# Keys and queries kept grouped by residue of the dilation, sorted where the projection is read

**Profile.** How to read it: one execution, slowest core, us unless ns; L and a number is a source line. 1 busy time by engine, 2 the same in 40 slices (tenths; PEclk the granted TensorE clock), 3 DMA queues, 4 the chain that set the end, 5 groups by cost and what they waited for, 6 DMA issues and landing times.

```text
span 1165.2 us, 24826 instructions; the slowest of 8 cores (1153.5 to 1165.2 us)
## 1 busy us (share of the span) xinstructions
PE 1038.2 (89%) x7432; PEld 525.4 (45%) x7432; DVE 725.9 (62%) x1223; ACT 680.3 (58%) x892; POOL 534.3 (46%) x621
## 2 busy tenths in 40 slices
PE   4889999898897979999989977669999999999982
PEld 1456454445454444645556442224444444444430
DVE  1454477677556858667956555646566667786454
ACT  1216567687756758777434466846776666762221
POOL 5336445355333434444746643403343544556654
PEclk9899999899989999999999997979999999999997
DMA  9997352444323353324354346875974666464622
GB/s 152 205 204 162 79 112 79 90 125 109 76 62 81 85 110 118 96 75 101 109 137 145 96 71 99 126 129 102 223 125 77 115 130 118 106 127 121 140 80 106
DMA packets 88880, 134.13 MB, mean 115 GB/s; under 512 B 15024, under 2 KB 40880, under 8 KB 88752
## 3 DMA queue, kind: packets, MB, share of 16 engines
q0 software_dynamic: 36880, 60.11, 33.2%
q1 hardware_dynamic: 51872, 72.45, 20.4%
HBM read 168.76 MB, written 8.45 MB: 152 GB/s over the span
## 4 chain that ended last, share of the span: by engine, by line
PE 66%; DMA 12%; DVE 9%; issue 5%; ACT 4%; POOL 2%; DVEq 1%; SPq 0%; ACTq 0%; POOLq 0%
PE p L612 21%; PE p L750 13%; PE p L740 8%; PE p L817 5%; DMA s_ACC<-rd 5%; PE pSS L778 4%; PE p L696 3%; DMA s_knks<-s_knks 3%; DVE s_RR L1092 3%; PE p L808 3%; DMA s_XT<-xT 2%; PE p L660 2%; DVE s_RR L1086 2%; PE pSS L626 2%; DMA rd<-s_rc 2%
## 5 line engine op out<-in xcount | busy, mean ns | idle before, releaser
L750 PE MATMUL p<-s_XT,s_wA 128*128 128x512 bf16 (+1 forms) x1088 | 257.9, 386 | 30.6 <-DMA s_XT<-xT 20.8
L1283 POOL TENSOR_TENSOR s_t<-s_knks,s_tabs 128x512 f32<-128x512 bf16 x120 | 151.5, 1269 | 106.4 <-DMA s_knks<-s_knks 95.2
L1291 POOL TENSOR_SCALAR_AFFINE_SELECT s_PP<-s_PP 128x512 bf16<-128x512 bf16 x96 | 71.6, 745 | 276.5 <-ACT s_PP L845 276.4
L750 PEld LDWEIGHTS p<-s_XT,s_wA 128*128 128x128 bf16 x1088 | 100.3, 100 | 168.1 <-issue 70.3
L1001 DVE SCALAR_TENSOR_TENSOR s_t<-p,s_cst,s_tabs 128x512 f32<-128x512 f32 x120 | 86.7, 734 | 118.6 <-ACT s_knks L929 112.5
L929 ACT ACTIVATE s_knks<-p,s_cst 128x512 bf16<-128x512 f32 x120 | 80.2, 672 | 131.5 <-PE p L750 109.7
L612 PE MATMUL p<-s_XT,s_wA 128*128 128x512 bf16 x624 | 146.6, 389 | 7.8 <-DVE s_knks L1104 7.8
L740 PE MATMUL p<-s_wA,s_XT 128*128 128x128 bf16 x1952 | 132.0, 228 | 7.3 <-DVE s_t L1001 6.1
L740 PEld LDWEIGHTS p<-s_wA,s_XT 128*128 128x128 bf16 x1952 | 123.4, 125 | 26.3 <-issue 24.1
L1012 DVE TENSOR_TENSOR s_KQV<-s_t 128x512 bf16<-128x512 f32 x120 | 101.7, 847 | 43.8 <-POOL s_t L1283 42.9
L845 ACT ACTIVATE s_PP<-pSS 128x1024 bf16<-128x1024 f32 x96 | 99.5, 1037 | 35.1 <-PE pSS L640 34.3
(11 more groups left out here) (124 smaller groups left out, 1758.3 us busy)
## 6 DMA issues: line engine op xcount, KB each, us to landing
s_tabs<-tab SPq DMA_DIRECT2D x126, 256.0 KB, 3.8
s_wA<-win POOLq DMA_DIRECT2D x117, 256.0 KB, 6.0
s_knks<-s_knks SPq DMA_DIRECT2D x232, 64.0 KB, 2.3
s_tabs<-win POOLq DMA_DIRECT2D x50, 256.0 KB, 5.6
s_XT<-xT POOLq DMA_DIRECT2D x7, 1024.0 KB, 54.5
s_ACC<-xres SPq DMA_DIRECT2D x10, 512.0 KB, 6.8
y<-s_ACC SPq DMA_DIRECT2D x10, 512.0 KB, 2.7
s_ACC<-rd SPq DMA_DIRECT2D x16, 256.0 KB
```

Source lines behind the costliest of these rows:

```text
L750: ins = pe.matmul(dst[:, 0:cols], lhsT=w[:, 128 * kc:128 * kc + 128], rhs=xcols(kc, lo, cols), start=(kc == 0), stop=(kc == 7))
L1283: pool.tensor_tensor(out=t2[i % NT2][:, 0:cols], in0=ks[i % NKN][:, 0:cols], in1=tab[e % NTAB][:, 512:512 + cols], op=ALU.mult).then_inc(s ...
L1291: pool.affine_select(out=p[:, :, 0, :], in_=p[:, :, 0, :], pattern=[[0, 4], [-1, 128]], base=0, channel_multiplier=1, compare_op=ALU.is_ge ...
```

**Old kernel.**

| what | value |
|---|---|
| median of 3 runs | 1164.83 us (1162.13 to 1175.76) |
| the profiled execution | 1166.74 us, span 1165.2 us on its slowest core |
| busy share of the span: TensorE, VectorE, ScalarE, GpSimd | 89%, 62%, 58%, 46% |
| cosine product, L1001, VectorE, x120 | 86.7 us, 734 ns each |
| bias and bf16 copy, L929, ScalarE, x120 | 80.2 us, 672 ns each |
| sine product, L1283, GpSimd, x120 | 151.5 us, 1269 ns each |
| sum into KT or QT, L1012, VectorE, x120 | 101.7 us, 847 ns each |
| reading the LRU bank, L863, ScalarE, contiguous, x64 | 43.8 us, 684 ns each |

**Task.**

```python
proj = x @ w_in[l] + b_in[l]
q, k, v, g_attn, u_lru, g_lru, gate_logits = jnp.split(proj, SPLIT_POINTS, axis=-1)
q = rope(q...) ; k = rope(k...)          # x1*cos - x2*sin, x2*cos + x1*sin
for g, (window, dilation) in enumerate(DILATION_GROUPS):
    o_g, lse_g = dilated_band_attention(q[:, :, g], k[:, :, g], v[:, :, g], window, dilation)

def dilated_band_attention(q, k, v, window, dilation):
    # (B, S) -> (B, dilation, blocks of 128): positions regrouped by residue mod dilation
    t = t.reshape(B, M, dilation, H, Dh).transpose(0, 2, 1, 3, 4)
    s = jnp.einsum('brnqhd,brnkhd->brnhqk', qb, kw) * (Dh ** -0.5)   # previous and current block of keys
    ...
attn = attn * silu(g_attn);  y_a = attn @ w_attn_proj
h = rg_lru(causal_depthwise_conv(u_lru));  y_b = (h * silu(g_lru)) @ w_lru_proj
merged = gates_A * y_a + gates_B * y_b ;  x = layer_norm(alpha * x + merged @ w_out + b_out)
```

**Modification.** For dilation d, KT and QT now hold all positions of residue 0, then all of residue 1, and so on. The scores read runs of neighbouring columns. The sorting is done by the readers of the projection bank: ScalarE (kn) and VectorE (t1) read the bank with a step of d elements and write runs; VectorE and GpSimd also read the cosine and sine tables with a step of d. The sum is written as d runs of 512/d columns. With d = 1 nothing differs. No instruction, transfer or wait is added or taken away. `dil(u)` is the dilation of unit u; `by_residue`, unchanged, still serves the values.

```diff
--- before.py
+++ after.py
@@ -309,6 +309,12 @@
 
         def by_residue(ap, d, s, m0, m1):
             return ap[:, m0:m1] if d == 1 else ap.rearrange("p (m r) -> p r m", r=d)[:, s, m0:m1]
+
+        def regroup(ap, d):
+            return ap if d == 1 else ap.rearrange("p (m r) -> p r m", r=d)
+
+        def grouped(ap, d):
+            return ap if d == 1 else ap.rearrange("p (r m) -> p r m", r=d)
 
         def x_keys(kc, d, tile):
             if tile < d:
@@ -616,8 +622,8 @@
                 d, ((s0, m0, p0, c0), (s1, m1, p1, c1)) = blocks(u, c)
                 step = 8 * u + c
                 off = 2048 // d
-                kcol = lambda hh, s, m: by_residue(KT[u % 2], d, s, off + m, off + m + 128)[64 * hh:64 * hh + 64]
-                qcol = lambda hh, s, m, cnt: by_residue(QT[u % 2], d, s, m, m + cnt)[64 * hh:64 * hh + 64]
+                kcol = lambda hh, s, m: KT[u % 2][64 * hh:64 * hh + 64, 4096 // d * s + off + m:][:, 0:128]
+                qcol = lambda hh, s, m, cnt: QT[u % 2][64 * hh:64 * hh + 64, 2048 // d * s + m:][:, 0:cnt]
                 if step:
                     pe.wait_ge(s_ex, step)
                 if c == 0:
@@ -926,8 +932,9 @@
                     if i >= NKN:
                         act.wait_ge(d_ks[i % NKN], 32 * ((i - NKN) // NKN + 1))
                     bias = col2(D_FBK + c - 12) if half == "h" else col(C_BIN + c)
-                    act.activation(out=kn[i % NKN][:, 0:cols], in_=bank("kq:%d" % i)[:, 0:cols], func=AF.Identity, bias=bias,
-                                   scale=1.0).then_inc(s_kn, 1)
+                    d = dil(u)
+                    act.activation(out=grouped(kn[i % NKN][:, 0:cols], d), in_=regroup(bank("kq:%d" % i)[:, 0:cols], d), func=AF.Identity,
+                                   bias=bias, scale=1.0).then_inc(s_kn, 1)
                 if n in R_U:
                     read_u(R_U[n])
                 if n in R_C:
@@ -998,8 +1005,9 @@
                 dve.wait_ge(d_cos[e % NTAB], 16 * (e // NTAB + 1))
                 if i >= NT1:
                     dve.wait_ge(s_rope, i - NT1 + 1)
-                dve.scalar_tensor_tensor(out=t1[i % NT1][:, 0:cols], in0=bank("kq:%d" % i)[:, 0:cols], scalar=bias, in1=tab[e % NTAB][:, 0:cols],
-                                         op0=ALU.add, op1=ALU.mult).then_inc(s_t1, 1)
+                d = dil(u)
+                dve.scalar_tensor_tensor(out=grouped(t1[i % NT1][:, 0:cols], d), in0=regroup(bank("kq:%d" % i)[:, 0:cols], d), scalar=bias,
+                                         in1=regroup(tab[e % NTAB][:, 0:cols], d), op0=ALU.add, op1=ALU.mult).then_inc(s_t1, 1)
 
             def add_sin(n):
                 i = ROPE_OF[n]
@@ -1008,8 +1016,11 @@
                 dve.wait_ge(s_t2, i + 1)
                 if u >= 2:
                     dve.wait_ge(s_S, 8 * (u - 1))
-                dst = QT[u % 2][:, c0:c0 + cols] if kind == "q" else KT[u % 2][:, c0 + (2048 if half == "m" else 0):][:, 0:cols]
-                dve.tensor_tensor(out=dst, in0=t1[i % NT1][:, 0:cols], in1=t2[i % NT2][:, 0:cols], op=ALU.add).then_inc(s_rope, 1)
+                d = dil(u)
+                dst, at = (QT[u % 2], c0) if kind == "q" else (KT[u % 2], c0 + (2048 if half == "m" else 0))
+                dst = dst[:, at:at + cols] if d == 1 else grouped(dst, d)[:, :, at // d:(at + cols) // d]
+                dve.tensor_tensor(out=dst, in0=grouped(t1[i % NT1][:, 0:cols], d), in1=grouped(t2[i % NT2][:, 0:cols], d),
+                                  op=ALU.add).then_inc(s_rope, 1)
 
             def accumulate(u, c):
                 step = 8 * u + c
@@ -1280,8 +1291,9 @@
                 pool.wait_ge(d_ks[i % NKN], 32 * (i // NKN + 1))
                 if i >= NT2:
                     pool.wait_ge(s_rope, i - NT2 + 1)
-                pool.tensor_tensor(out=t2[i % NT2][:, 0:cols], in0=ks[i % NKN][:, 0:cols], in1=tab[e % NTAB][:, 512:512 + cols],
-                                   op=ALU.mult).then_inc(s_t2, 1)
+                d = dil(SLOTS[n][1])
+                pool.tensor_tensor(out=grouped(t2[i % NT2][:, 0:cols], d), in0=grouped(ks[i % NKN][:, 0:cols], d),
+                                   in1=regroup(tab[e % NTAB][:, 512:512 + cols], d), op=ALU.mult).then_inc(s_t2, 1)
 
             def keep(u, c):
```

**Effect.** The changed kernel took 1169.21 us (median of 21 runs), the kernel before 1165.99 us (median of 21 on the same chips). Disturbed executions, in which some cores ran at a lower clock, are left out of all ratios.

A forecast was written before the change was run, and what follows sets the result against it. The prediction took TensorE to set the pace from about 130 to 740 us. From 1165 us it took off 34 for the scores and added 17 for waits, giving 1148; it predicted 1147 us, range 1128 to 1172.

The forecast's parts named there:

- 17 us that come back as waits: On TensorE: half of ScalarE's extra 34 us from strided reads, counted as returning in waits, 17 us.
- The scores save 34 us of TensorE's time, 25 us in dilation 16 and 9 in dilation 4: Score matmuls on TensorE: contiguous reads save 256 x 0.1 = 25 us in dilation 16, 9 us more in dilation 4.
- All 34 us come off the run, since TensorE sets the pace: From about 130 to 740 us: TensorE sets the pace, busy 500 of 550 us, so the whole 34 us counts.
- VectorE's cosine product takes 34 us more: VectorE's strided reads in 84 rotary slots: if priced like ScalarE's strided write, about 84 x 0.4 = 34 us more.
- ScalarE takes 34 us more, and half of that returns as waits: ScalarE's strided reads in 84 rotary slots: about 84 x 0.4 = 34 us more, of which 17 us return as TensorE waits.
- GpSimd takes 50 us more: GpSimd's strided reads in 84 rotary slots: about 84 x 0.6 = 50 us more.
- The way to the other side was a reader chain that lags by over a microsecond: Rotary slots: GpSimd and VectorE at half rate or worse with step 16, over 34 us return as waits, time 1180 us.

**Why the prediction was wrong.**

The forecast was 1147 us: 34 us of TensorE's time saved, less 17 us that come back as waits because the readers of the projection bank get longer. Measured were 1169.21 us against 1165.99, 0.48% slower (0.26 to 0.71%). The time lay inside the stated range, on the other side of the kernel before. The saving was counted at 34 us and was worth 10.5; the readers were counted at 17 us and cost about 20.

The main cause: the sorted layout sped up the scores, which is worth 10.5 us of run time (with the score reads alone put in runs the kernel took 1155.44 us, ratio 0.991), and paid for it with rotary tables read with a step, which cost about 19 us (with both tables read in runs the changed kernel took 1152.55 us, ratio 0.9885 instead of 1.0048). The cosine table alone is 14 of these 19 us (1157.63 us with only that table in runs).

Point by point:

- *The scores save 34 us of TensorE's time, 25 us in dilation 16 and 9 in dilation 4.* Right: the score matmuls went from 110.1 to 75.8 us.
- *All 34 us come off the run, since TensorE sets the pace.* This is the step that failed: they were worth 10.5 us. TensorE was busy 500 of 550 us between 150 and 700 us, which was read as "TensorE sets the pace", and the 50 us of waits were taken as fixed but for the readers' 17 us. They are not: with both tables in runs, so that the readers cost no more than before, TensorE's busy time between 130 us and the last cosine product fell by 27 us and its idle time rose by 14, and that stretch got 13 us shorter. TensorE came sooner to banks that VectorE had not read yet, and its waits on the cosine product rose: between 130 and 660 us, as a mean of the eight cores, they were 21.9 us before, 30.4 with the score reads alone put in runs, though the product was as short as before, and 39.5 in the changed kernel. The mean granted clock in the stretch went from 0.97 to 0.96, and to 0.95 in the changed kernel.
- *VectorE's cosine product takes 34 us more.* Right in size (86.7 to 117.5 us, 30.8 more), and for both steps: single products took 1.13 us in a unit of dilation 4 and 1.06 to 1.10 us in one of dilation 16, against 0.75 us before. The Trainium skill, page "SBUF — State Buffer", section "Specifications (TRN2)", gives 16-byte lines and wants two hits in a line for full bandwidth. A step of four fp32 is 16 bytes, so one hit in each line, and the trace agrees with that rule. The reason was half wrong: only the table's step costs, and the bank's step is free (733 ns with the bank alone read with a step).
- *ScalarE takes 34 us more, and half of that returns as waits.* Wrong: ScalarE's copy stayed at 672 ns. The price was taken from a strided write to SBUF (1144 ns, which is 0.46 us over a contiguous one and not the 0.4 that was used), while this is a strided read of PSUM. The 17 us were charged to the wrong engine, and that they are near the readers' measured cost is luck: with the strided readers and the old scores the kernel took 1185.48 us, 21.1 us more (ratio 1.0181).
- *GpSimd takes 50 us more.* Too high, at 0.6 us a slot, a price that came from no row: 151.5 to 171.5 us, 20 us, which costs about 5 us of run time, give or take 4. The Trainium skill, page "GPSIMD Engine Reference", section "7. Performance pitfalls for Q7 kernels", puts a read with a step of over 8 bytes in SBUF at 50% more per element for a Q7 kernel. Here the 84 strided products took 20 / 84 = 0.24 us more on 1.27 us, which is 19%: in this tensor operation one of two operands has the step, and the measurement decides.
- *The way to the other side was a reader chain that lags by over a microsecond.* It took less: 0.37 us on VectorE and 0.24 us on GpSimd per slot were enough, since the gain that they had to outweigh was 10.5 and not 34 us.

What gives back most of the scores' saving even with cheap readers is open in part. The trace shows it as TensorE's waits, but not what would take them away. It is not VectorE's load: with 23 us less work in its sums of weighted values the kernel did not change (ratio 0.9987 alone, 0.9888 with the scores in runs against 0.991 without). With nearly 80 us of ScalarE's work left out, the scores were worth 1.8% instead of 0.9%, but with an interval of 1.0% either way, and they added as much to TensorE's waits as without it (14.4 and 14.8 us, means of the eight cores).

**What to carry to other kernels.**

A saving on an engine that is 92% busy is not worth its size when half of the other 8% are waits on banks that another engine frees in order (21.9 of 40.9 us of waits in the kernel before, between 130 and 660 us, means of the eight cores): look at who frees what it takes next, and price the change in that engine's instruction first. When a layout is sorted on the way through a reader, let the step fall on the PSUM operand and store the SBUF table already in the order in which it is read. Here the change with tables read in runs was 19 us faster than as it was made, and 13 us faster than the kernel before. That run read unsorted tables, so it shows the time and not the right angles; a kernel with sorted tables in memory was not run.

**What the runs showed of the hardware.**

- Reads of PSUM in fp32 with a step of 4 or 16 elements cost ScalarE and VectorE nothing (672 and 733 ns for 128x512, as without a step). The same steps in an fp32 table in SBUF, with the bank read with a step beside it, cost VectorE 0.31 to 0.38 us on 0.75 us, and a step of 16 no more than one of 4.
- Matmuls that read both weights and moving data with a step of 16 bf16 columns took 0.214 us for 128 columns, and 0.111 us in runs.
- VectorE's instructions changed in length though nothing in them had changed. With the score reads alone put in runs, and GpSimd's sine product as long as before (1264 and 1269 ns), VectorE's largest group of scans went from 1450 to 1560 ns and the sum into KT and QT from 847 to 868 ns. In the changed kernel with only the sine table strided they took 1593 and 913 ns, with both tables in runs 1560 and 892 ns. So what stands beside them in time matters, and the change with the score reads alone (110 and 21 ns) is no smaller than the one between the last two kernels (33 and 21 ns), which differ in GpSimd's read alone. No run isolated the cause.
- Leaving out 23 us of work on VectorE, or nearly 80 us on ScalarE, changed the kernel by less than its interval (3 and 6 us), while 31 us more in the VectorE instruction that TensorE waits for most cost 14 us.
